# Transpositions by the transpose instruction, and fewer columns in two products of a gated delta rule

## What was changed

Five steps of the delta rule that turned a 128x128 block by a product with the identity now use the transpose instruction: the keys, the values, the normalized keys back, the system, and the output. The sums of squares now multiply by one column of ones instead of 64, with the results side by side in PSUM. The first product of each level now moves only the even blocks of the running inverse (64 columns for a head instead of 128) and writes them side by side into the lower half of A, and ScalarE reads them from there.

```diff
-    sums_in = staticmethod(lambda t: t[:, :, :].rearrange("p h n -> p (h n)").rearrange("p (i n) -> p i n", n=64))
@@ tensor
-                    last = pe.matmul(self.sums_in(B[b])[:, i, :], self.kwd[b][:, i, :], K.ones[:, 0:64], start=True, stop=True)
+                    last = pe.matmul(B[b][:, 0, i:i + 1], self.kwd[b][:, i, :], K.ones[:, 0:1], start=True, stop=True)
...
-                    last = pe.matmul(B[b][:, h, :], self.raw[b][:, GH + h, :], K.ident[:, :], start=True, stop=True)
+                    last = pe.transpose(B[b][:, h, :], self.raw[b][:, GH + h, :], K.ident[:, :])
...
-                    last = pe.matmul(A[b][:, h, :], self.raw[b][:, 2 * GH + h, :], K.ident[:, :], start=True, stop=True)
+                    last = pe.transpose(A[b][:, h, :], self.raw[b][:, 2 * GH + h, :], K.ident[:, :])
...
-                    last = pe.matmul(B[b][:, h, :], self.kn[b][:, h, :], K.ident[:, :], start=True, stop=True)
+                    last = pe.transpose(B[b][:, h, :], self.kn[b][:, h, :], K.ident[:, :])
...
-                    last = pe.matmul(A[b][:, h, :], self.el[b][:, h, :], K.ident[:, :], start=True, stop=True)
+                    last = pe.transpose(A[b][:, h, :], self.el[b][:, h, :], K.ident[:, :])
...
-                        last = pe.matmul(A[b][:, h, :], self.atm[b][:, h, :], self.x[b][:, h, :], start=True, stop=True)
+                        last = pe.matmul(self.halves(self.low(A[b])[:, h * 64:h * 64 + 64], l), self.atm[b][:, h, :],
+                                         self.even(self.x[b][:, h, :], l), start=True, stop=True)
...
-                    last = pe.matmul(A[b][:, h, :], self.kn[b][:, h, :], K.ident[:, :], start=True, stop=True)
+                    last = pe.transpose(A[b][:, h, :], self.kn[b][:, h, :], K.ident[:, :])
@@ scalar
-                    act.activation(self.evens(self.y[l % 2][b][:, :, :], l), self.evens(A[b][:, :, :], l), ACT.Copy).then_inc(S["ycopy"], 1)
+                    act.activation(self.evens(self.y[l % 2][b][:, :, :], l), self.halves(self.low(A[b]), l), ACT.Copy).then_inc(S["ycopy"], 1)
@@ vector
-                dve.tensor_scalar(st[:, b, 0:8], self.sums_in(B[b])[:, :, 0], EPS, None, ALU.add).then_inc(S["sums"], 1)
+                dve.tensor_scalar(st[:, b, 0:8], B[b][:, 0, 0:8], EPS, None, ALU.add).then_inc(S["sums"], 1)
```

## The program it belongs to

```python
q = l2_normalize(q.reshape(bsz, t, GDN_HEADS, GDN_DK)) * (GDN_DK ** -0.5)
k = l2_normalize(k.reshape(bsz, t, GDN_HEADS, GDN_DK))
...
a_mat = jnp.where(strict, jnp.einsum('bhnid,bhnjd->bhnij', kb, k) * decay, 0.0)
rhs = jnp.concatenate([v * beta[..., None], kb * jnp.exp(gc)[..., None]], axis=-1)
sol = lax.linalg.triangular_solve(a_mat + eye, rhs, left_side=True, lower=True, unit_diagonal=True)
u, w = sol[..., :dv], sol[..., dv:]
...
def step(s, xs):
    q_c, k_c, u_c, w_c, qk_c, gl_c = xs
    v_new = u_c - jnp.einsum('bhck,bhkv->bhcv', w_c, s)
    o = jnp.einsum('bhck,bhkv->bhcv', q_c, s) + jnp.einsum('bhij,bhjv->bhiv', qk_c, v_new)
    s = s * gl_c[..., None, None] + jnp.einsum('bhck,bhcv->bhkv', k_c, v_new)
    return s, o
...
o = rms_norm(o, out_gain) * jax.nn.silu(z)
```

## Where the time went without the edit

| what | value |
|---|---|
| time, median of 3 runs | 4540.87 us (4540.6 to 4541.23) |
| the profiled execution, its own time | 4540.6 us |
| its span | 4539.4 us |
| mean granted TensorE clock | 0.914 of full |
| TensorE matmul (PE) busy | 3956.1 us, 87% |
| TensorE weight load (PEld) busy | 3135.0 us, 69% |
| VectorE (DVE) busy | 2131.3 us, 47% |
| ScalarE (ACT) busy | 1527.8 us, 34% |
| GpSimd (POOL) busy | 687.9 us, 15% |

### Its profile

The page is one execution under the profiler, slowest core; times in us unless marked ns, Lnnn a source line. Parts: engine busy times, 40 slices in busy tenths (PEclk is TensorE's granted clock), DMA queues, the critical chain, the costliest instruction groups (busy, mean ns, idle before and its releaser), DMA issues. The chain is left out here.

```text
span 4539.4 us, 51715 instructions
## 1 busy us (share of the span) xinstructions
PE 3956.1 (87%) x19610; PEld 3135.0 (69%) x19610; DVE 2131.3 (47%) x4240; ACT 1527.8 (34%) x2433; POOL 687.9 (15%) x547
## 2 busy tenths in 40 slices
PE   7779787888769875888888879989999999979999
PEld 4445454455458554787777764479999999958777
DVE  5528988988943582333433322224444444430200
ACT  2115555665635232333433321122222222221211
POOL 0000000000000002222332221111111111124443
PEclk9889998999979687888988889999999999989999
DMA  2242222120142102111111123311212121145433
GB/s 92 76 111 64 56 60 64 37 72 29 54 161 78 36 12 62 27 40 33 30 33 30 26 68 97 102 44 37 56 37 56 37 56 37 47 156 165 130 111 112
DMA packets 286839, 298.46 MB, mean 66 GB/s; under 512 B 33599, under 2 KB 231103, under 8 KB 281626
## 3 DMA queue, kind: packets, MB, share of 16 engines
q1 hardware_dynamic: 271278, 256.80, 19.9%
q0 software_dynamic: 2112, 20.97, 1.2%
q10 hardware_dynamic: 13264, 18.25, 1.2%
HBM read 202.15 MB, written 94.10 MB: 65 GB/s over the span
## 5 line engine op out<-in xcount | busy, mean ns | idle before, releaser
L530 PE MATMUL chan_p_g<-ht,chan_w 128*128 128x412 f32 (+1 forms) x1760 | 675.9, 527 | 63.4 <-ACT chan_flat L578 34.1
L914 PE MATMUL up_p_g<-ht_high,up_wh 128*128 128x412 f32 (+1 forms) x1760 | 617.1, 351 | 0.0
L914 PE MATMUL up_p_g<-ht_low,up_wh 128*128 128x412 f32 (+1 forms) x1760 | 615.1, 349 | 0.0
L914 PE MATMUL up_p_g<-ht_high,up_wl 128*128 128x412 f32 (+1 forms) x1760 | 614.8, 349 | 0.0
L530 PEld LDWEIGHTS chan_p_g<-ht,chan_w 128*128 128x128 f32 x1760 | 341.4, 197 | 309.2 <-issue 228.9
L932 ACT ACTIVATE up_pre<-up_p_g 128x412 f32<-128x412 f32 (+1 forms) x220 | 113.3, 515 | 748.0 <-PE up_p_g L914 748.0
L1294 ACT ACTIVATE chan_signed<-chan_sc,chan_trial 128x512 bf16<-128x512 f32 (+6 forms) x224 | 304.9, 1361 | 148.5 <-DVE chan_trial L1349 127.7
L914 PEld LDWEIGHTS up_p_g<-ht_high,up_wh 128*128 128x128 f32 x1760 | 331.3, 188 | 1.4 <-issue 0.2
L914 PEld LDWEIGHTS up_p_g<-ht_low,up_wh 128*128 128x128 f32 x1760 | 331.2, 188 | 1.2
L914 PEld LDWEIGHTS up_p_g<-ht_high,up_wl 128*128 128x128 f32 x1760 | 331.1, 188 | 0.5
L984 DVE TENSOR_SCALAR up_acc<-up_pre,up_taps 128x2048 f32<-128x2048 f32 x44 | 59.3, 1347 | 573.4 <-ACT up_pre L932 573.4
(11 more groups left out here) (549 smaller groups left out, 6951.4 us busy)
## 6 DMA issues: line engine op xcount, KB each, us to landing
down_a<-scratch_act SPq DMA_DIRECT2D x88, 512.0 KB, 3.7
scratch_act<-up_acc SPq DMA_DIRECT2D x22, 1028.0 KB, 5.2
up_w<-in_w_up SPq DMA_DIRECT2D x44, 512.0 KB, 6.4
chan_iq<-scratch_iq SPq DMA_DIRECT2D x28, 512.0 KB, 7.3
scratch_qkv<-chan_acc SPq DMA_DIRECT2D x12, 1028.0 KB, 4.6
mid_raw<-scratch_qkv SPq DMA_DIRECT2D x16, 768.0 KB, 5.3
chan_w<-in_w_in SPq DMA_DIRECT2D x22, 512.0 KB, 4.6
proj_x<-in_x_prompt SPq DMA_DIRECT2D x16, 512.0 KB, 3.5
```

Source lines behind the costliest of these rows:

```text
L530: last = pe.matmul(p_g[u % BANKS][:, 0:cols.stop - cols.start], weights[:, k, :], K.ht[:, k, cols], start=(k == 0), stop=(k == KD - 1))
L914: last = pe.matmul(p_g[u][:, 0:cols.stop - cols.start], wp[s][:, k, :], hp[:, k, cols], start=(k == 0 and m == 0), stop=(k == KD - 1 and m ...
```

## Timing with the edit

Change in run time: +0.96%.

The changed kernel took 4588.55 us (median of 4 runs, 4585.16 to 4597.04) against 4541.05 us: the ratio is 1.0096, with a 95% interval of 1.0076 to 1.0116. It is slower by about 1%.

What follows compares the result with a forecast made beforehand. TensorE was taken to bound the delta-rule stage only in part, waits for VectorE and ScalarE filling the rest. Transpositions gave 18 us and shorter products 1 us: 4541 - 19 = 4522 us, range 4498 to 4539 us.

Steps and rivals of the forecast that it cites:

- The pitch: Delta-rule products: weights loaded once per record set it; eight records take 0.95 to 1.06 us with 128, 64 or 1 column.
- a gain of about 1 us: Sums of squares and first product of each level: fewer columns save some 0.1 us at most per group, counted as 1 us.
- 36 us of work: Five transposed groups in each of 16 chunks: about 0.45 us saved per group of four heads, 36 us at full clock.
- Half of that, 18 us: Transpositions in the delta rule: half of the 36 us saved on TensorE was counted as realized, 18 us.
- The two waits named in the prediction: TensorE waiting before the first level for the masked factor, 37.0 us, and before the sums for the squares, 38.7 us.
- The other side: Delta-rule clock: 0.83 instead of 0.86 over 766 busy us costs about 27 us; slower by over 0.2% had chance 0.08.

## Afterwards

### Why the prediction was wrong

The prediction was 4522 us; the kernel took 4588.55 us. The main cause is the first product of each level: with 64 columns instead of 128 it moves fewer columns in the same time, TensorE runs longer at half clock (1.2 instead of 2.4 GHz), and the records around it take longer too. That product narrowed alone made the kernel 0.83% slower (4579.26 us, interval of the ratio 1.0059 to 1.0106); the delta-rule stage, from the sums of squares to the output projection, had 328.8 us at half clock instead of 237.6. Moving its 64 columns twice, the second copy to a place that nobody reads, gave the time of before again (4540.49 us, ratio 0.9999). In the whole change, TensorE's busy time at half clock grew from 192.5 to 304.5 us, worth about 56 us (an estimate, half of the difference), and its idle time by 17.8 us, against 37.6 us less in the transpositions: about the 34.1 us by which the stage grew.

Step by step:

- **The pitch (the time from one record to the next) is set by the weights, so fewer columns save nothing.** Right at full clock: 16 narrow records took 1.90 us, 16 wide ones 1.95 us, and the weight loads of either 1.87 us.
- **So the narrower products are worth a gain of about 1 us.** This step failed, and it is the main one. The number of columns does not set the pitch, but it did bear on the clock. Both narrower products alone made the kernel 1.14% slower (4594.75 us). With only the first product narrowed, the steps that invert the system level by level took 443.5 us instead of 410.7, with VectorE, ScalarE and GpSimd working as long as before, and the stage grew by 36.6 us.
- **The transpositions take 36 us of work off TensorE.** The size was right: in the changed kernel their five groups went from 92.6 to 55.0 us of busy time.
- **Half of that, 18 us, reaches the end, and waits for other engines swallow the rest.** The waits took about what was counted, though not where; the half that was to reach the end did not. With the transpositions alone the stage took 906.2 us for 906.6, and the kernel 1.0008 of the time (0.9995 to 1.0021). TensorE's idle time in the stage grew by 16.1 us. The two waits named in the prediction hardly changed, 39.4 us for the squares (38.7 before) and 35.9 us ahead of the first level (37.0 before); smaller ones grew, such as the one for the normalized keys, from 6.4 to 14.0 us. The clock took the other half: TensorE's busy time at half clock grew from 192.5 to 234.2 us, worth about 21 us (an estimate, half of the difference), so busy time fell by only 16.5 us, as much as idle time grew. The level steps took 409.1 us (410.7 before), so this loss lies outside them, in the steps that hold the transpositions.
- **The other side: a sparser stream is granted 0.83 instead of 0.86, and the kernel ends near 4549 us.** The mechanism was named, and it did happen: with the transpositions alone the stage's clock fell from 0.87 to 0.83, and the 21 us that this cost are near the 27 us set against the gain. But it had too small a chance (0.08 for slower), and it went by a sparser stream of records; that fewer columns in as many records lower the clock too was not seen. The whole change fell to 0.80 in the stage.

The Trainium skill, "TensorE: Matmul & The Clock Gate", Part 1, says that the throttled state is the default and that activity releases it. The trace agrees that what TensorE does decides its clock: with the narrow first product it ran from 1889.51 to 1901 us without idle time before a record and stayed at half clock, and with the 64 columns moved twice the mean clock of the same level steps went from 0.67 back to 0.83. The Trainium skill's page "Perfetto Trace Analysis", section Transposes, advises the transpose instruction for a transposition instead of a matmul. Here that halved the records and gained no time (ratio 1.0008), since waits and the clock took back what the records gave.

What stays open: the cost of the one-column sums by themselves. Beside the transpositions they moved the ratio from 1.0008 to 1.0026, and beside the narrow first product from 1.0083 to 1.0114, both within overlapping intervals. Nor is it shown whether the transpositions lost clock by the columns that they leave out or by the idle time in their place.

### What to carry to other kernels

Where short products are paced by their weight loads, as here (16 records in 1.90 to 1.95 us, their weight loads in 1.87 us), columns are free in the pitch but were not in the clock: cutting them can cost more than it could ever save, and moving useless ones can be free. Before work is taken off TensorE in a stage whose granted clock is well below 1, compare the half-clock time of a trial run as well as the work: 36 us of work saved by the transpositions were worth nothing here, with 16 us more of idle time and 68 us more at half clock. Read the durations of groups that the change does not touch, beside the granted clock: here untouched products grew from 297 to 310 ns as the clock fell from 0.87 to 0.80.

### What the runs showed of the hardware

- TensorE stayed at its lower level with no idle time between records: 12 us in a row in the level steps with the narrow first product, while the same steps with 128 columns ran at the full level. From its fall the clock stayed low there for 41 us with 64 columns and for 17 us with 128.
- A transposition held the clock up as a product does: with the transpositions done twice over the delta-rule stage had 232.3 us at half clock, with the products that they replace 237.6 us, and with the transpositions done once 305.5 us.
- Redundant work was free: 320 more transpositions cost no time that could be measured (ratio 1.0007, 0.9991 to 1.0022, against 1.0008 without them).
